# A blocked triangular inverse in an RWKV scan: its levels in two stretches of the pipeline instead of one

## The chip, the cores and the metric

The kernel runs on one core of one Trainium2 chip. The metric is device time in microseconds: the median of the runs shown. A profile is one further execution, recorded by the hardware profiler. Engines are named as the profile names them: PE (TensorE; PEld its weight loads), DVE (VectorE), ACT (ScalarE), POOL (GpSimd), SP (the queue that issues most transfers).

## The reference, cut to what matters

The model is a stack: a sparse attention mixer, an MLP, an RWKV-7 mixer, an MLP, and then a second block (gated FFN, convolution and mLSTM mixer, gated FFN) on 512 tokens of width 1024, all in float32. The change lies in the RWKV-7 mixer, whose recurrence runs over time for each of 16 heads of 64:

```python
def step(state, inp):
    r_t, w_t, k_t, v_t, kk_t, b_t = inp
    sa = jnp.einsum('bhvk,bhk->bhv', state, -kk_t)
    state = (state * w_t[:, :, None, :] + sa[..., None] * b_t[:, :, None, :]
             + v_t[..., None] * k_t[:, :, None, :])
    y = jnp.einsum('bhvk,bhk->bhv', state, r_t)
    return state, y
_, y = lax.scan(step, state0, (tm(rh), tm(wh), tm(kh), tm(vh), tm(kk), tm(bh)))
```

Around it stand projections for r, k and v, low-rank products for the decay w, the rate a and the gate g, a normalisation over each head, and an output projection.

## The kernel before

**The scan in chunks.** The 512 tokens are cut into 4 chunks (NB) of 128 (P). Inside a chunk the recurrence is solved at once: with Gram products of the decayed a, b, k and r, the sum over `sa` is a unit lower-triangular system, whose inverse is built by doubling: seven levels (LEVELS), block sizes 1 to 64. Two heads (u = 0, 1) form a pair of 128 rows, and there are 8 pairs (KT).

**One pair's work.** `head(j)` prepares: PE makes the decay and rate products (L1862, L1863), ACT the tanh and exponentials, DVE a scan (L2064) and some 16 more operations; PE adds three small products (`kn`, `bonus`, `vt`). `first(j)` is the first Gram (L1892), whose masked copy is the triangle `k.LT` (`cut`, L2127). `rest(j)` turns b and k on PE, and makes three more Grams and their masked copies `k.GM`. `invert(j)` runs the levels on `k.IX`, which begins as the identity, copied there by POOL (L2305). A level is: PE multiplies the even blocks of X by the odd rows of the triangle (`lx`, L1928; for levels 1 to 5 POOL has copied these rows into one of three buffers `k.LC`, L2312); DVE masks the result (`mx`, L2145); meanwhile ACT copies the odd columns of X (L2248), PE transposes them (L1938) and ACT copies that back (L2254); PE multiplies both (`xm`, L1950), and DVE adds the result to X (`inv`, L2157). A level is done in two halves of two chunks each. At the end PE turns X (L1958) and ACT keeps it (`k.XT`, L2261). `states(j)` then goes through the four chunks: product `rh`, copy by ACT, product with X (`sa`), copy, products for the next state and the output `y`, and DVE makes the next state; last come the head means (L2006) and the sum of squares (L2009).

**The order.** Every engine runs a fixed list, written by the same generators. In stretch j, `core_order` interleaves two lists step by step (`spread`): `first(j)` and `invert(j)`, 45 steps, and `states(j-1)`, `rest(j)`, `head(j+1)`, 33 steps one after the other. There are nine stretches; the last interleaves `states(7)` with seven of the eight gate products (L2029, L2030). Buffers that outlive a stretch (`k.AT`, `k.BK`, `k.GM`, and the state factors) are double. The PSUM has eight banks, taken in turn by `take`, which waits for the release of what held the bank before; one is kept for the variances.

**What surrounds it.** `load_pieces` issues weight pieces of 1 MB on SP into three buffers `k.raw`, in turn; `cut_hi` (ACT, L466) and `cut_lo` (POOL, L497) split each into two parts for the three products of `mm3` (L514 to L516). Ahead of the scan stand the pieces of v, r and k; after it the gate piece `g2` (not split) and four pieces `rwkv_wo`. `rwkv_out_scalar` cuts the first two of these and then makes the operands of the output projection. The residual stream is `k.X`, 128 x 8 x 512; it isn't read or written between the norm ahead of the RWKV mixer and its output projection. In the scan's scope the operand buffers are given up and their room is used by `core_memory`.

Of the kernel before, what the change touches and what calls it, by code (L numbers as in the profile page):

```python
# [13 lines left out]
P = 128  # L14
# [141 lines left out]
class Signals:  # L156


    def __init__(self, new):
# [8 lines left out]
        self.mix_loaded = new("mix_consts_loaded", 16)  # L168
        self.stored = new("stored", 16)
# [1387 lines left out]
def rwkv_sync(k, mlp_stage):  # L1557
    k.sp.wait_ge(*k.s.linear.at((mlp_stage, KT - 1)))
    for n, (dst, name) in enumerate(((k.WA[:, :, 0:HD], "rwkv_w1"), (k.WA[:, :, HD:P], "rwkv_a1"), (k.G1, "rwkv_g1"))):
        k.sp.dma_start(dst, k.io[name][0].rearrange("(k p) n -> p k n", p=P)).then_inc(  # L1560
            *k.s.low_loaded.tick(*(["all"] if n == 2 else [])))


def low_wa_tensor(k):
    pe, s = k.pe, k.s
    pe.wait_ge(*s.low_loaded.at("all"))
    for c, at in ((W_, 0), (A_, HD)):
        out = take(k, ("low", c), s.low_act, c, keep=True)
# [140 lines left out]
def rwkv_scalar(k, mlp_stage):  # L1709
# [7 lines left out]
    for g in range(2):  # L1717
        for k0 in range(0, KT, 4):
            cut_hi(k, k.turn("act", "v") + 1)
            was, low = low, low + 4 * low_steps(g, k0)  # L1720
            for c, end, out, fn in ((W_, 8, k.TW, ACT.Tanh), (A_, 16, k.TA, ACT.Copy)):
                if was < end <= low:
                    act.wait_ge(*s.low.at((c, KT - 1)))
                    act.activation(out[:, :], k.bank["low", c][0:HD, :], fn).then_inc(*s.low_act.tick(c))
# [52 lines left out]
def core_memory(k, ctx):  # L1777
    sb = lambda n, sh: k.sb(n, sh, F32, ctx)
    k.W2 = sb("rw_w2a2", [HD, 2, D])
    k.const_scan = k.constants("scan", ctx)  # L1780
    k.AT = [sb(f"rw_at{i}", [P, T]) for i in range(2)]
# [12 lines left out]
    k.PM, k.PE_ = [sb(f"rw_mid{i}", [P, NB]) for i in range(2)], [sb(f"rw_end{i}", [P, NB]) for i in range(2)]  # L1794
# [24 lines left out]
def spread(a, steps_a, b, steps_b):  # L1819

    done = 0
    for n in range(steps_a):
        next(a, None)
        while done * steps_a < (n + 1) * steps_b:
            next(b, None)
            done += 1
    for _ in chain(a, b):
        pass


FIRST, INVERT, STATES, REST, HEAD, GATES = 1, 6 * LEVELS + 2, 3 * NB + 2, 4, 15, 2 * (KT - 1)


def core_order(head, first, invert, states, rest, gates):
# [4 lines left out]
    for j in range(KT + 1):  # L1839
# [1060 lines left out]
```

## Time and profile before

| | us |
|---|---|
| median of 3 runs | 2907.42 (2899.21 to 2911.61) |
| the profiled execution | 2908.89 |
| its span, first to last instruction | 2907.3 |
| the scan: from the first triangle's mask to the last gate product | 865.45 to 1332.90 |

The span is shorter than the execution by what lies around the instructions. Busy times are unions on an engine; a matmul counts from its issue until its modelled end, so that a busy PE may still be waiting. PEclk is the granted TensorE clock as a share of full speed.

### The profile page before, as it was taken

Reading aid. Unit: us, or ns where it says so; the run is one execution under the profiler, and the core shown is the slowest. Engines: PE = TensorE matmul, PEld = TensorE weight load, DVE = VectorE, ACT = ScalarE, POOL = GpSimd, SP = SyncE. Lnnn points to the kernel's source line nnn. Section 1 sums busy time; section 2 is a strip of 40 time slices with the busy share of each in tenths; the row PEclk is TensorE's granted clock in tenths of the full one; section 3 lists DMA queues with packets and bytes.
Section 4 is the critical chain, followed back from the end, with each engine's and each line's share of the span. In section 5 each row is a group of like instructions: output and inputs, shape, how many; then the busy total and the mean of one; then the engine's idle time right before and its main releaser. Section 6 shows DMA issues by size and latency. Waiting matters only on the chain.

```text
span 2907.3 us, 32586 instructions
## 1 busy us (share of the span) xinstructions
PE 2685.2 (92%) x13134; PEld 2042.6 (70%) x13134; DVE 1087.1 (37%) x1914; ACT 885.4 (30%) x1321; POOL 1005.2 (35%) x399
## 2 busy tenths in 40 slices
PE   8989999988988889998999998999979988799997
PEld 6757788875656667665788886888857624588885
DVE  3763411227524554445411305212243534521124
ACT  3353422322332322333331423222232232322221
POOL 6575344441220000002344342444444311344441
PEclk9999999999986876888999999999979987799998
DMA  4201232231110000001223232233213200132320
GB/s 137 67 21 59 87 102 88 101 117 59 58 49 1 1 1 1 1 1 58 87 101 95 93 102 73 87 102 102 74 64 102 73 0 29 58 101 90 99 94 37
DMA packets 124669, 194.41 MB, mean 67 GB/s; under 512 B 9077, under 2 KB 55626, under 8 KB 124522
## 3 DMA queue, kind: packets, MB, share of 16 engines
q1 hardware_dynamic: 123264, 189.12, 20.4%
q10 hardware_dynamic: 1258, 3.21, 0.4%
q8 instruction: 107, 1.75, 0.3%
q14 instruction: 40, 0.33, 0.0%
HBM read 190.21 MB, written 2.10 MB: 66 GB/s over the span
## 4 chain that ended last, share of the span: by engine, by line
PE 81%; DVE 11%; issue 3%; ACT 3%; POOL 1%; DMA 0%; DVEq 0%; ACTq 0%; SPq 0%; POOLq 0%
PE bank L514 21%; PE bank L515 20%; PE bank L516 20%; PE bank L1950 2%; PE bank L1928 1%; PE bank L1938 1%; PE bank L2549 1%; DVE h_lo L611 1%; PE bank L2550 1%; PE bank L1892 1%; DVE score L908 1%; POOL prob L1030 1%; PE bank L1982 1%; DVE top L905 1%; DVE ssq L643 1%
## 5 line engine op out<-in xcount | busy, mean ns | idle before, releaser
L497 POOL TENSOR_TENSOR w_lo<-raw,w_hi 128x2048 fp32r<-128x2048 f32 (+2 forms) x174 | 789.9, 4540 | 1281.0 <-ACT w_hi L466 1281.0
L514 PE MATMUL bank<-h_hi,w_lo 128*128 128x512 f32 x1832 | 735.0, 401 | 43.1 <-DVE h_lo L611 32.1
L515 PE MATMUL bank<-h_lo,w_hi 128*128 128x512 f32 x1832 | 721.6, 394 | 0.0
L516 PE MATMUL bank<-h_hi,w_hi 128*128 128x512 f32 x1832 | 721.2, 394 | 0.0
L466 ACT ACTIVATE w_hi<-raw 128x2048 fp32r<-128x2048 f32 (+2 forms) x174 | 327.3, 1881 | 797.6 <-PE bank L516 797.6
L514 PEld LDWEIGHTS bank<-h_hi,w_lo 128*128 128x128 f32 x1832 | 348.4, 190 | 154.1 <-DVE h_lo L611 37.8
L515 PEld LDWEIGHTS bank<-h_lo,w_hi 128*128 128x128 f32 x1832 | 349.2, 191 | 74.0 <-issue 3.8
L516 PEld LDWEIGHTS bank<-h_hi,w_hi 128*128 128x128 f32 x1832 | 348.9, 190 | 74.1
L514 PE MATMUL bank<-u_hi,w_lo 128*128 128x512 f32 x512 | 199.2, 389 | 0.0
L515 PE MATMUL bank<-u_lo,w_hi 128*128 128x512 f32 x512 | 199.2, 389 | 0.0
L516 PE MATMUL bank<-u_hi,w_hi 128*128 128x512 f32 x512 | 199.2, 389 | 0.0
L514 PE MATMUL bank<-f_hi,w_lo 128*128 128x512 f32 x352 | 137.1, 390 | 2.8 <-POOL w_lo L497 2.8
L515 PE MATMUL bank<-f_lo,w_hi 128*128 128x512 f32 x352 | 136.9, 389 | 0.0
L516 PE MATMUL bank<-f_hi,w_hi 128*128 128x512 f32 x352 | 136.9, 389 | 0.0
L1390 DVE TENSOR_TENSOR scratch<-bank,diag 128x512 f32<-128x512 f32 x44 | 30.4, 692 | 281.4 <-PE bank L516 281.4
L514 PEld LDWEIGHTS bank<-u_hi,w_lo 128*128 128x128 f32 x512 | 96.1, 188 | 20.0
L515 PEld LDWEIGHTS bank<-u_lo,w_hi 128*128 128x128 f32 x512 | 96.1, 188 | 20.0
L516 PEld LDWEIGHTS bank<-u_hi,w_hi 128*128 128x128 f32 x512 | 96.1, 188 | 19.9
L1287 DVE TENSOR_TENSOR u_lo<-scratch,u_hi 128x512 fp32r<-128x512 f32 x64 | 70.4, 1100 | 87.3 <-ACT u_hi L1313 87.3
L2157 DVE TENSOR_TENSOR rw_x<-rw_x,bank 128x128 f32<-128x128 f32 x224 | 53.5, 283 | 121.9 <-PE bank L1950 120.9
L1282 DVE SCALAR_TENSOR_TENSOR scratch<-bank,diag 128x512 f32<-128x512 f32 x64 | 43.8, 684 | 143.4 <-PE bank L516 143.4
L1236 DVE TENSOR_TENSOR x_t<-bank,x_t 128x512 f32<-128x512 f32 x32 | 22.0, 688 | 178.8 <-PE bank L516 178.8
(361 smaller groups left out, 3421.7 us busy)
## 6 DMA issues: line engine op xcount, KB each, us to landing
raw<-in_w_ffn_in SPq DMA_DIRECT2D x88, 512.0 KB, 4.7
raw<-in_mlp_w_up SPq DMA_DIRECT2D x32, 1024.0 KB, 5.5
raw<-in_mlp_w_down SPq DMA_DIRECT2D x32, 1024.0 KB, 5.1
raw<-in_w_ffn_out SPq DMA_DIRECT2D x20, 1024.0 KB, 5.0
raw<-in_rwkv_w_rkv SPq DMA_DIRECT2D x12, 1024.0 KB, 5.1
raw<-in_w_mix_in SPq DMA_DIRECT2D x12, 1024.0 KB, 5.1
raw<-in_dsa_w_in SPq DMA_DIRECT2D x8, 1024.0 KB, 5.3
raw<-in_dsa_w_o SPq DMA_DIRECT2D x8, 512.0 KB, 6.0
```

The costliest lines, as they stand in the source:

```text
L466: act.activation(k.Wh[w][:, 0:n], raw[:, 0:n], ACT.Copy).then_inc(*s.w_hi.tick(i))
L497: pool.tensor_tensor(k.Wl[w][:, 0:n], raw[:, 0:n], k.Wh[w][:, 0:n], ALU.subtract).then_inc(*s.w_lo.tick(i))
L514: pe.matmul(out, wl, xh, start=first, stop=False)
L515: pe.matmul(out, wh, xl, start=False, stop=False)
L516: return pe.matmul(out, wh, xh, start=False, stop=last)
L611: k.dve.scalar_tensor_tensor(out=k.Hl[:, j, :], in0=k.X[:, j, :], scalar=gain, in1=k.Hh[:, j, :], op0=ALU.mult, op1=ALU.subtract).then_inc ...
L643: engine.tensor_tensor(ssq[:, :], ssq[:, :], k.squares[slot][:, :], ALU.add).then_inc(*adder.tick((stage, j, g)))
L1282: dve.scalar_tensor_tensor(out=u[:, :], in0=k.bank[("up", l, g), o][:, :], scalar=0.0, in1=k.rb, op0=ALU.max, op1=ALU.mult).then_inc(*s.up ...
L1287: dve.tensor_tensor(k.Ul[:, o, :], u[:, :], k.Uh[:, o, :], ALU.subtract).then_inc(*s.u_lo.tick((l, g, o)))
L1390: dve.tensor_tensor(slot(f), b, k.rb, ALU.mult).then_inc(*s.up_scaled.tick((tag, g, f)))
L1950: mm = pe.matmul(outs[u][:, t * HD:t * HD + HD], xt, k.MX[hs, 2 * half + t, :], start=True, stop=True)
L2157: dve.tensor_tensor(x, x, k.bank["xm", j, lv, half, u][:, 0:2 * HD].rearrange("p (c n b) -> p c n b", c=2, b=1 << lv), ALU.add).then_inc(* ...
```

## The change

The levels of pair j are cut at SPLIT = 4. Levels 0 to 3 run in stretch j, beside the preparation of pair j+1; levels 4 to 6 and the turn run in stretch j+1; `states(j)` moves to stretch j+2. There are ten stretches. Three lists are interleaved by `weave`, each evenly over the stretch: low levels (13 steps), high levels (11), and states, rest and head (33) in the order of before. The five first gates run in stretch 8, two in stretch 9. A level is no longer done in halves: one step covers all four chunks. `k.LT`, `k.IX` and the level buffers become double, `k.AT`, `k.BK`, `k.GM` and the state factors triple. Room for the third `k.GM` and `k.BK` is `k.X`, which SP stores to memory ahead of the mixer and reads back after the last state; room for the second `k.LT` and `k.IX` is a weight buffer, so that the second `rwkv_wo` piece is loaded after the scan, behind the read of X. POOL copies odd rows for both pairs, in a written order. The inputs of the decay and rate products share one tile, tanh(w) on rows 0 to 63 and a on rows 64 to 127.

```diff
+    k.sp.wait_ge(*k.s.x.at((mlp_stage, KT - 1)))
+    k.sp.dma_start(k.io["x_kept"], k.X[:, :, :]).then_inc(*k.s.x_kept.tick("x"))
+
+def core_sync(k):
+
+    k.sp.wait_ge(*k.s.state_mm.at(("end", KT - 1)))
+    k.sp.dma_start(k.X[:, :, :], k.io["x_kept"]).then_inc(*k.s.x_back.tick("x"))
...
-    k.BK = [sb(f"rw_bk{i}", [P, 2, NB, P]) for i in range(2)]
-    k.GM = [[sb(f"rw_g{i}{u}", [P, 3, NB, P]) for u in range(2)] for i in range(2)]
-    k.LT = sb("rw_lt", [P, NB, 2, P])
+    kept = k.X[:, :, :].rearrange("p k t -> p (k t)")
+    k.BK = [sb(f"rw_bk{i}", [P, 2, NB, P])[:, :, :, :] for i in range(2)] + [
+        kept[:, 6 * T:8 * T].rearrange("p (x c t) -> p x c t", x=2, c=NB)]
+    k.GM = [[sb(f"rw_g{i}{u}", [P, 3, NB, P])[:, :, :, :] for u in range(2)] for i in range(2)] + [
+        [kept[:, 3 * u * T:3 * (u + 1) * T].rearrange("p (n c t) -> p n c t", n=3, c=NB) for u in range(2)]]
+    slot = k.raw[([p[0] for p in k.pieces].index("g2") + 2) % 3][:, :]
+    spare = [slot[:, i * 2 * T:(i + 1) * 2 * T].rearrange("p (c u t) -> p c u t", c=NB, u=2) for i in range(2)]
+    k.LT = [sb("rw_lt", [P, NB, 2, P])[:, :, :, :], spare[0]]
+    k.IX = [sb("rw_x", [P, NB, 2, P])[:, :, :, :], spare[1]]
...
+def weave(*parts):
+
+    for _, n in sorted(((i + 0.5) / steps, n) for n, (_, steps) in enumerate(parts) for i in range(steps)):
+        next(parts[n][0], None)
+    for part, _ in parts:
+        for _ in part:
+            pass
+
+SPLIT = 4
+FIRST, LOW, HIGH, STATES, REST, HEAD = 1, 3 * SPLIT, 3 * (LEVELS - SPLIT) + 2, 3 * NB + 2, 4, 15
+
+def core_order(head, first, levels, turn, states, rest, gates):
 
 
     for _ in head(0):
         pass
-    for j in range(KT + 1):
-        one, steps = (chain(first(j), invert(j)), FIRST + INVERT) if j < KT else (gates(), GATES)
-        other = chain(states(j - 1) if j else (), rest(j) if j < KT else (), head(j + 1) if j + 1 < KT else ())
-        spread(one, steps, other, STATES * (j > 0) + REST * (j < KT) + HEAD * (j + 1 < KT))
-
-
...
-        pe.matmul(w[:, :], k.W2[:, 0, js], k.TW[:, :], start=True, stop=True)
-        pe.matmul(a[:, :], k.W2[:, 1, js], k.TA[:, :], start=True, stop=True).then_inc(*s.lora.tick(j))
+        pe.matmul(w[:, :], k.W2[0:HD, js], k.TWA[0:HD, :], start=True, stop=True)
+        pe.matmul(a[:, :], k.W2[HD:P, js], k.TWA[HD:P, :], start=True, stop=True).then_inc(*s.lora.tick(j))
...
+    def levels(j, first, last):
+
+        x = k.IX[j % 2]
+        for lv in range(first, last):
+            if lv:
+                pe.wait_ge(*s.inv.at((j, lv - 1)))
+            else:
+                pe.wait_ge(*s.masked.at((j, 1, 0)))
+                pe.wait_ge(*s.ident_put.at(j))
+            if 0 < lv < LEVELS - 1:
+                pe.wait_ge(*s.l_odd.at((j, lv)))
+            out = take(k, ("lx", j, lv), s.mx, (j, lv))
+            for t in range(NB):
+                for u in range(2):
+                    mm = pe.matmul(out[HD * u:HD * u + HD, t * HD:t * HD + HD], odd_rows(k, j, lv, u, t),
+                                   blocks(x[:, t, u, :], lv, 0), start=True, stop=True)
+            mm.then_inc(*s.lx.tick((j, lv)))
+            yield
+            if lv:
+                out = take(k, ("xt", j, lv), s.xt, (j, lv))
+                pe.wait_ge(*s.x_odd.at((j, lv)))
+                for t in range(NB):
+                    mm = pe.transpose(out[:, t * P:t * P + P], k.XO[lv >= SPLIT][:, t, :, :].rearrange("p u t -> p (u t)"), c("ident"))
+                mm.then_inc(*s.x_turned.tick((j, lv)))
+            yield
+            outs = [take(k, ("xm", j, lv, u), s.inv, (j, lv, u)) for u in range(2)]
+            pe.wait_ge(*s.mx.at((j, lv)))
+            if lv:
+                pe.wait_ge(*s.xt.at((j, lv)))
+            for t in range(NB):
+                for u in range(2):
+                    hs = slice(HD * u, HD * u + HD)
+                    xt = k.XC[lv >= SPLIT][hs, t, :] if lv else c("odd_rows")[hs, :]
+                    mm = pe.matmul(outs[u][:, t * HD:t * HD + HD], xt, k.MX[lv >= SPLIT][hs, t, :], start=True, stop=True)
+            mm.then_inc(*s.xm.tick((j, lv)))
+            yield
+
+    def turn(j):
+        pe.wait_ge(*s.inv.at((j, LEVELS - 1)))
...
+    def levels(j, first, last):
+        for lv in range(first, last):
+            dve.wait_ge(*s.lx.at((j, lv)))
+            dve.tensor_tensor(k.MX[lv >= SPLIT][:, :, :], by_chunk(k.bank["lx", j, lv][:, 0:NB * HD]),
+                              c(f"level{lv}").unsqueeze(1).to_broadcast([P, NB, HD]), ALU.mult).then_inc(*s.mx.tick((j, lv)))
+            yield
+            yield
+            dve.wait_ge(*s.xm.at((j, lv)))
+            if lv:
+                dve.wait_ge(*s.x_turned.at((j, lv)))
+            for u in range(2):
+                x = k.IX[j % 2][:, :, u, :].rearrange("p c (n h b) -> p c n h b", h=2, b=1 << lv)[:, :, :, 0, :]
+                dve.tensor_tensor(x, x, k.bank["xm", j, lv, u][:, 0:NB * HD].rearrange("p (c n b) -> p c n b", c=NB, b=1 << lv),
+                                  ALU.add).then_inc(*s.inv.tick((j, lv, u), *([(j, lv)] if u else [])))
+            yield
+
...
+    def levels(j, first, last):
+        for lv in range(first, last):
+            if lv:
+                act.wait_ge(*s.inv.at((j, lv - 1)))
+                act.activation(k.XO[lv >= SPLIT][:, :, :, :].rearrange("p c u (n b) -> p (c u n) b", b=1 << lv),
+                               level_column(k.IX[j % 2], lv, 1), ACT.Copy).then_inc(*s.x_odd.tick((j, lv)))
+            yield
+            if lv:
+                act.wait_ge(*s.x_turned.at((j, lv)))
+                act.activation(k.XC[lv >= SPLIT][:, :, :], k.bank["xt", j, lv][:, :], ACT.Copy).then_inc(*s.xt.tick((j, lv)))
+            yield
+            yield
+
...
 def core_gpsimd(k):
     pool, s = k.pool, k.s
     pool.wait_ge(*s.linear.at(("rwkv_k", KT - 1)))
-    pool.memset(k.LT[:, :, :, :], 0.0).then_inc(*s.cleared.tick())
+    pool.wait_ge(*s.x_kept.at("x"))
     for i in range(2):
+        pool.memset(k.LT[i], 0.0).then_inc(*s.cleared.tick())
+    for i in range(3):
         for u in range(2):
-            pool.memset(k.GM[i][u][:, :, :, :], 0.0).then_inc(*s.cleared.tick(*(["all"] if (i, u) == (1, 1) else [])))
-    for j in range(KT):
+            pool.memset(k.GM[i][u], 0.0).then_inc(*s.cleared.tick(*(["all"] if (i, u) == (2, 1) else [])))
+
+    def odd(j, lv, free):
+
+        if free:
+            pool.wait_ge(*s.lx.at(free))
+        pool.tensor_copy(k.LC[LC_OF[lv]].rearrange("p c u (n b) -> p (c u n) b", b=1 << lv),
+                         level_column(k.LT[j % 2], lv, 1)).then_inc(*s.l_odd.tick((j, lv)))
+
+    for j in range(KT + 1):
+        if j < KT:
+            if j > 1:
+                pool.wait_ge(*s.x_turned.at((j - 2, LEVELS, 1)))
+            pool.tensor_copy(k.IX[j % 2].rearrange("p c u t -> p (c u) t"),
+                             k.c("ident").unsqueeze(1).to_broadcast([P, 2 * NB, P])).then_inc(*s.ident_put.tick(j))
+            pool.wait_ge(*s.masked.at((j, 1, 0)))
+            odd(j, 1, (j - 1, 3) if j else None)
         if j:
...
+            odd(j - 1, 4, (j - 2, 5) if j > 1 else None)
+        if j < KT:
+            odd(j, 2, (j - 1, 2) if j else None)
+        if j:
+            odd(j - 1, 5, (j - 1, 4))
+        if j < KT:
+            odd(j, 3, (j, 1))
...
+    dve.wait_ge(*s.x_back.at("x"))
...
-            load_pieces(k, len(k.pieces))
+            load_pieces(k, [p[0] for p in k.pieces].index("g2") + 2)
...
+                core_sync(k)
+            load_pieces(k, len(k.pieces))
```

The waits and indices of the other functions follow: `j % 2` becomes `j % 3` for the triple buffers, and waits on pair j-2 become waits on j-3.

## Rows read from the trace of the kernel before

**Rows 1.** The page: busy time by engine, and the chain that ended last.
```profile
PE 2685.2 (92%) x13134; PEld 2042.6 (70%) x13134; DVE 1087.1 (37%) x1914; ACT 885.4 (30%) x1321; POOL 1005.2 (35%) x399
...
PE 81%; DVE 11%; issue 3%; ACT 3%; POOL 1%; DMA 0%; DVEq 0%; ACTq 0%; SPq 0%; POOLq 0%
```

**Rows 2.** Windows of the scan, a row for each stretch shown, busy us.
```profile
core 0: us, PE busy (x) PEld busy (x) DVE busy (x) ACT busy (x) POOL busy (x), PEclk, DMA share, GB/s
865.45:914.54 49.09, 42.85 (x344) 30.76 (x342) 26.57 (x70) 14.50 (x35) 4.25 (x6) 0.61 0.01 1
...
969.46:1024.16 54.70, 49.20 (x432) 37.01 (x432) 28.24 (x75) 17.68 (x48) 4.24 (x6) 0.81 0.01 1
1024.16:1078.80 54.64, 49.17 (x432) 36.97 (x432) 28.26 (x76) 17.69 (x48) 4.24 (x6) 0.81 0.01 1
1078.80:1140.29 61.49, 56.50 (x432) 42.55 (x432) 28.36 (x76) 17.79 (x48) 4.25 (x6) 0.69 0.01 1
1140.29:1201.72 61.43, 56.54 (x432) 42.61 (x432) 28.35 (x75) 17.78 (x48) 4.25 (x6) 0.69 0.01 1
...
1256.34:1300.40 44.06, 39.87 (x400) 33.37 (x401) 17.91 (x58) 13.34 (x40) 2.99 (x5) 0.81 0.01 1
1300.40:1332.90 32.50, 29.16 (x127) 13.64 (x125) 3.53 (x7) 11.01 (x24) 0.00 (x0) 1.00 0.00 1
sum 467.45, PE 421.61 PEld 310.83 DVE 217.81 ACT 145.17 POOL 32.72; mean PE 46.85 PEld 34.54 DVE 24.20 ACT 16.13 POOL 3.64
```

**Rows 3.** Waits in the scan: us in total, times, the longest.
```profile
DVE rw_x L2157 <- PE bank L1950: 120.9, 69, 4.8
...
PE bank L1928 <- DVE rw_lt L2127: 10.7, 8, 1.5
```

**Rows 4.** Groups by shape in the scan: busy us, mean ns, idle before.
```profile
L2157 DVE TENSOR_TENSOR rw_x<-rw_x,bank 128x128 f32<-128x128 f32 x224 | 53.5, 283 | 121.9 <-PE bank L1950 120.9
...
L2248 ACT ACTIVATE rw_x_odd<-rw_x 128x256 f32<-128x256 f32 x96 | 38.2, 413 | 43.6 <-DVE rw_x L2157 43.6
...
L2254 ACT ACTIVATE rw_xt_odd<-bank 128x256 f32<-128x256 f32 x96 | 36.2, 382 | 55.3 <-PE bank L1938 53.3
...
L2145 DVE TENSOR_TENSOR rw_mx<-bank,const_rwkv 128x128 f32<-128x128 f32 x112 | 31.3, 287 | 35.0 <-PE bank L1928 34.1
...
L2064 DVE TENSOR_TENSOR_SCAN scratch<-const_scan,scratch 128x512 f32<-128x512 f32 x8 | 10.0, 1252 | 0.0
...
L2261 ACT ACTIVATE rw_xt<-bank 128x512 f32<-128x512 f32 x16 | 8.7, 595 | 18.3 <-PE bank L1958 18.3
...
L2116 DVE TENSOR_TENSOR scratch<-scratch,bank 128x512 f32<-128x512 f32 x8 | 5.5, 682 | 0.1
```

**Rows 5.** Timeline of the third stretch: start, us, operation, count, idle before.
```profile
966.52 1.08 PE L1958 MATMUL bank<-const_core,rw_x 128*128 128x128 f32 x8 [0.23 <-DVE rw_x L2157]
...
967.52 1.16 PE L1892 MATMUL bank<-rw_at,rw_bt 64*128 64x128 f32 x16
...
970.75 0.46 PE L1928 MATMUL bank<-rw_x,rw_lt 128*64 128x64 f32 x8 [1.48 <-DVE rw_lt L2127]
970.76 0.65 POOL L2312 COPY ssq_gained<-rw_lt 128x512 f32<-128x512 f32 x1 [1.84 <-DVE rw_lt L2127]
...
986.29 1.11 PE L1950 MATMUL bank<-rw_mx,rw_xt_odd 64*128 64x64 f32 x16
...
994.79 0.66 PE L1906 MATMUL bank<-const_core,rw_bt 128*128 128x128 f32 x4
```

**Rows 6.** Timeline of the scan's end, and one row of the transfer list.
```profile
1327.16 1.12 PE L2006 MATMUL bank<-rw_r,const_rwkv 128*128 128x512 f32 x2
...
1333.40 3.70 ACT L466 ACTIVATE w_hi<-raw 128x2048 fp32r<-128x2048 f32 x2
...
1345.38 0.63 ACT L2359 ACTIVATE h_hi<-scratch 128x512 fp32r<-128x512 f32 x1 [8.28 <-DVE scratch L2346]
...
raw<-in_rwkv_w_o SPq DMA_DIRECT2D x4, 1024.0 KB, 5.0
```

More of the change, by code:

```diff
@@ L1720, in rwkv_scalar @@
             was, low = low, low + 4 * low_steps(g, k0)
-            for c, end, out, fn in ((W_, 8, k.TW, ACT.Tanh), (A_, 16, k.TA, ACT.Copy)):
+            for c, end, rows, fn in ((W_, 8, slice(0, HD), ACT.Tanh), (A_, 16, slice(HD, P), ACT.Copy)):
                 if was < end <= low:
                     act.wait_ge(*s.low.at((c, KT - 1)))
-                    act.activation(out[:, :], k.bank["low", c][0:HD, :], fn).then_inc(*s.low_act.tick(c))
+                    act.activation(k.TWA[rows, :], k.bank["low", c][rows, :], fn).then_inc(*s.low_act.tick(c))
             if (g, k0) == (1, 0):
@@ L1812, in grams @@
 def grams(k, j):
-    i = j % 2
+    i = j % 3
     return ((k.BT, k.AT[i], "s_lt_t"), (k.BT, k.R[:, j, :], "s_le_t"),
             (k.K[:, j, :], k.AT[i], "s_lt_t"), (k.K[:, j, :], k.R[:, j, :], "s_le_t"))
[L1819 to L1831, printed above, removed]
@@ L1845, in odd_rows @@
-def odd_rows(k, lv, u, ch):
+    for j in range(KT + 2):
+        parts = []
+        if j < KT:
+            parts.append((chain(first(j), levels(j, 0, SPLIT)), FIRST + LOW))
+        if 0 < j <= KT:
+            parts.append((chain(levels(j - 1, SPLIT, LEVELS), turn(j - 1)), HIGH))
+        if j >= KT:
+            parts.append((gates(*((0, 5) if j == KT else (5, KT - 1))), 10 if j == KT else 4))
+        parts.append((chain(states(j - 2) if j > 1 else (), rest(j) if j < KT else (), head(j + 1) if j + 1 < KT else ()),
+                      STATES * (j > 1) + REST * (j < KT) + HEAD * (j + 1 < KT)))
+        weave(*(p for p in parts if p[1]))
@@ L1962, in states @@
     def states(j):
-        i = j % 2
         for ch in range(NB):
@@ L1981, in states @@
                 hs = slice(HD * u, HD * u + HD)
-                mm = pe.matmul(out[:, hs], k.XT[i][:, ch, u, :], k.RH[:, hs], start=True, stop=True)
+                mm = pe.matmul(out[:, hs], k.XT[j % 2][:, ch, u, :], k.RH[:, hs], start=True, stop=True)
             mm.then_inc(*s.state_mm.tick(("sa", j, ch)))
@@ L2010, in states, with gates @@
                   stop=(j == KT - 1)).then_inc(*s.varied.tick(j))
-    def gates():
-        for j in range(KT - 1):
+    def gates(first, last):
+        for j in range(first, last):
             gate_tile_tensor(k, j)
@@ L2016, in gates @@
             yield
-    core_order(head, first, invert, states, rest, gates)
+    core_order(head, first, levels, turn, states, rest, gates)
     gate_tile_tensor(k, KT - 1)
@@ L2185, in states, with gates @@
         yield
-    def gates():
-        for _ in range(2 * (KT - 1)):
+    def gates(first, last):
+        for _ in range(2 * (last - first)):
             yield
-    core_order(head, first, invert, states, rest, gates)
+    core_order(head, first, levels, turn, states, rest, gates)
     dve.wait_ge(*s.rw_root.at("var"))
@@ L2281, in states, with gates @@
         yield
-    def gates():
-        for j in range(KT - 1):
+    def gates(first, last):
+        for j in range(first, last):
             gate_tile_scalar(k, j)
@@ L2287, in gates @@
             yield
-    core_order(head, first, invert, states, rest, gates)
+    core_order(head, first, levels, turn, states, rest, gates)
     act.wait_ge(*s.varied.at(KT - 1))
```

147 lines of the change are left out of this document (38 added, 109 removed).

## The prediction

> **What bounds the kernel now.** The totals come first [rows 1]: PE is busy 92% of the span and 81% of the chain that ended last is PE's, so other engines matter only where PE waits for them. But that is an average. The change touches one stage, the scan of the rwkv mixer, so the second view is that stage cut at the instants at which the mask of a pair's first Gram begins: nine stretches, 467.45 us together [rows 2]. The reader is to see three things there. The six full stretches (the second to the seventh, four of them in the rows) hold the same instructions, 432 matmuls in each, and yet four last some 54.7 us and two some 61.5; the granted clock differs, 0.81 against 0.69. Transfers are idle (1 GB/s), so no load is late inside. And DVE is busy 28 of 55 us, ACT 18, POOL 4: nothing but PE is near full, and PE's own figure contains the waits inside pipelined matmuls.
>
> Third, the waits in the stage [rows 3]: DVE sits 121 us waiting for the level updates, idle time of an engine that is not the bound; what PE itself waits for is small and falls at one place, the mask of the new triangle (10.7 us over 8 pairs). So the stage is a lockstep: PE works through a fixed list, for part of the time at half clock, and DVE's part of the preparation runs nearly back to back at the end of each stretch.
>
> **What half a clock costs.** With two levels (1.2 and 2.4 GHz) a mean of 0.81 is 38% of a stretch at the lower one, and 0.69 is 62%. So 54.70 us contain 20.8 us of low time and 61.49 contain 38.1: 17.3 us more of it, 6.79 us longer, 0.39 us for each us spent low. With that each stretch has a length at full clock: the first 49.09 - 0.39 x 38.3 = 34.2, the full ones 46.6 each, the eighth 37.5, the last 32.5 (it had 1.00). Sum 383.8; the clock costs the other 83.6 us, and low time is 46% of the stage.
>
> **The change part by part, at full clock.**
>
> *Merging the halves.* DVE's 28 additions of 283 ns and 14 maskings of 287 a pair become 14 and 7 of twice the width. Width 256 is not in the rows; between 283 ns at 128 and 682 ns at 512 [rows 4] a line gives 416 (bounds 283 and 566, one pass or two). DVE saves 11.9 - 8.7 = 3.2 us a pair (bounds 0 and 6). ACT's 12 copies of 413 and 12 of 382 become 6 and 6; at 512 columns the trace has 595 ns from PSUM, and I take 625 for the strided one: 9.5 - 7.3 = 2.2 us. PE's instructions stay. A level's own chain gets longer, since no half starts while the other is under way: copy 0.63, four transposes 0.66, copy 0.60, update 1.11 [rows 5], two additions 0.83, and 0.05 between them: some 4.1 us.
>
> *Two stretches for the levels.* A full stretch now holds four levels of pair j (3.1 + 3 x 4.1 = 15.4 us of chain), three of pair j-1 with its turn (some 14), the states of j-2, the rest of j and the preparation of j+1. Neither chain comes near 46 us, so the levels don't set the length. They hardly did before: seven half-chains of 2.6 us are 18. What sets it is the other list, which still runs in its order.
>  - States: from the first level product (970.75) to the end of the sum of squares (994.9) they took 24 us, with some 10 us low, so 20 at full clock. State copies now meet fewer small operations on DVE, but wider ones; I take 18.
>  - Rest: 994.9 to 1001.6 before; I take 6.
>  - Preparation: DVE's own 11.8 us (most of 0.68, the scan 1.25), three merged levels (3.8), two masks still to cut (1.5), the next triangle's two (1.4), back to back but for 2: 20.5.
>  - A new wait: POOL copies the odd rows of level 4 of j-1 behind those of level 1 of j, and both behind the mask of j. PE's first high product stands third in its list, so PE stands there 0.65 + 0.61 = 1.25 us longer (the first of the two copies is in [rows 5]); queued behind it are the second state product of j-2 and everything after. And the turn, which filled this place, is gone from it: DVE has 0.83 + 0.68 + 0.68 + 1.5 us and 1.4 us of masks ahead, POOL 1.25, PE in that time 1.8 us of products. Its gap of 1.48 us [rows 5] grows to some 4.5.
>
> Sum of a full stretch: 18 + 6 + 20.5 + 1.3 = 46, against 46.6. In itself it gains nearly nothing; bounds 42 and 50, two us either way for the states and for the preparation.
>
> *The ends.* Before: one stretch without states, six full ones, one without preparation, one of states and gates. After: ten, five of them full. The first has no states and four levels for seven: DVE's 26.6 us lose seven levels of 1.7 and gain four of 1.25, 19.7, and of the 7.6 us without DVE four sevenths stay: 24. The second adds three levels (3.8), waits (3) and the POOL copies: 32. Then 5 x 46 = 230. The eighth has no preparation, but its last levels and the turn run on alone: 34. A chain of states alone is 12.1 us: the last stretch, 32.5, less 5.7 after its mean product begins [rows 6], less seven gates of 2.1. So the ninth is 12.1 + 5 x 2.1 + 4 for the part of three levels that fills no wait = 27, and the tenth 12.1 + 2 x 2.1 + 5.7 = 22. Sum 369, against 383.8.
>
> *Clock.* The share of low time is taken, stretch by stretch, from its likeness before: the first 75%, the second 50%, the five full ones 42% (between 38 and 62, nearer to the four), the eighth 35%, the last two none. A length at full clock is divided by 1 - 0.39 x share: 33.9 + 39.8 + 275 + 39.4 + 27 + 22 = 437. That is 30 us less.
>
> *Decay and rate products.* The second now reads rows 64 to 127. Before, four instructions of some 0.43 us run one behind the other. Gram pairs, which alternate between the halves of the rows, take 1.16 us for 16 instructions of 128 columns, where 8 on all 128 rows take 1.08 [rows 5]: two at a time. Bounds 0 and 0.43 us a pair; I take 0.25, 2 us in all. The Trainium skill (TensorE: Matmul & The Clock Gate, "The mechanism", under row and column tiling) says that matmuls on different row groups overlap; by it the whole 0.43 would go, 3.4 us instead of 2.
>
> *Putting X by.* X (2,048 KB) is stored behind the low-rank loads on SP's queue and read back after the last state. 1,024 KB land in 5.0 us [rows 6], so some 10 us each. The store stands ahead of the fourth v piece, while three are loaded; POOL waits for it 190 us later: nothing. The read, and the second output piece that is moved behind it, would land by 1325 + 15 = 1340. ACT, which cuts both output pieces ahead of the operands, would end at 1342 instead of 1337.1; its next job comes at 1345.38 [rows 6]. Hidden; each us beyond 1345 would cost one.
>
> *Clearing and banks.* POOL clears a triangle and two Gram sets more, 3.7 us, and ends near 852; the first mask is at 865.45. Hidden. PSUM's seven turning banks are taken 60 times a stretch instead of 87: no new wait.
>
> Together 32 us. The profiled execution took 2908.9 us (span 2907.3), 1.5 above the median of the three shown, 2907.4: 2908.9 - 32 - 1.5 = 2875.
>
> **Rivals.** *The clock stays down* (the other side). PE's longer gap at each stretch's start and its thin work in the preparation could leave the stage as the fifth and sixth stretches were, 62% low: 369 / (1 - 0.39 x 0.62) = 487 us, 19 more, 2926. For it: every stretch but the last had low time, the thin first one most (0.61). Against: four of six full ones stayed at 0.81, and the ninth and tenth are like the last (1.00). It is slower by 14.5 us from 60% on. The Trainium skill (TensorE: Matmul & The Clock Gate, "What's actually happening") calls the low clock the default, which activity releases; the 0.61 of the thin first stretch and the 1.00 of the last agree.
>
> *Two chains fill PE's waits.* If independent levels keep PE at work and low time falls to 20%, 369 / 0.922 = 400, 67 less: 2840. For it: PE idles 5.5 us in 54.7 [rows 2]. Against: the preparation is DVE's, back to back.
>
> *It gives nothing.* Two more turnovers and the POOL wait eat the ends: at 50 us, a full stretch's upper bound, the sum is 389 at full clock and 461 at the same shares, 6 less, 2901.
>
> **How the numbers follow.** About 0.5% (14.5 us) is what a measurement of this kernel can tell from no change. Forecast (15 to 50 less, 2857 to 2893): 0.46. Two chains: 0.2. Nothing: 0.2. Clock down: 0.14. So faster 0.66, same 0.2, slower 0.14. The range leaves out a tenth on each side: from 2836, beyond the second rival's time, to 2922, short of the first's.
>
> **What would show it.** Five full stretches of 53 to 57 us at 0.77 to 0.82; the last two together near 49; additions of 0.42 us; the first high product released by POOL, some 1.3 us after the mask's end. It is wrong if full stretches fall under 50 us, if 0.69 is their rule, or if ACT waits for the second output piece past 1345.

## The result, and the profile after

The changed kernel takes 2923.98 us (median of 17 runs, 2908.96 to 2944.93); the kernel before took 2907.51 beside it (17 runs). The ratio is 1.0063, with a 95% interval of 1.0039 to 1.0086: slower, by 0.6%. The profiled execution has a span of 2923.3 us against 2907.3, so 16.0 more.

The scan of the changed kernel, cut again where the mask of a pair's first Gram begins (windows, a row for each stretch; the last two rows but the sum are the two stretches of gates and states):

```profile
core 0: us, PE busy (x) PEld busy (x) DVE busy (x) ACT busy (x) POOL busy (x), PEclk, DMA share, GB/s
871.41:902.94 31.53, 24.20 (x224) 18.32 (x222) 20.54 (x39) 8.58 (x15) 3.85 (x4) 0.72 0.00 1
902.94:937.42 34.48, 28.47 (x336) 23.93 (x336) 23.05 (x48) 11.37 (x21) 4.80 (x6) 0.81 0.01 2
937.42:995.30 57.88, 46.72 (x432) 37.02 (x432) 25.74 (x54) 15.93 (x35) 4.03 (x6) 0.76 0.01 1
995.30:1060.16 64.86, 53.83 (x432) 42.64 (x432) 25.75 (x55) 15.93 (x35) 4.02 (x6) 0.66 0.00 1
...
1254.71:1296.00 41.29, 37.81 (x427) 30.70 (x428) 16.49 (x38) 13.03 (x30) 4.16 (x7) 0.92 0.01 1
1296.00:1325.00 29.00, 26.81 (x204) 16.75 (x203) 5.43 (x14) 10.38 (x24) 0.00 (x0) 1.00 0.00 1
1325.00:1353.20 28.20, 23.01 (x105) 11.53 (x104) 5.61 (x7) 7.12 (x17) 0.00 (x0) 0.82 0.30 111
sum 481.79, PE 402.35 PEld 308.76 DVE 199.87 ACT 130.14 POOL 32.93; mean PE 40.23 PEld 30.88 DVE 19.99 ACT 13.01 POOL 3.29
```

Beside [rows 2] the reader sees the loss at once. The scan takes 481.8 us where it took 467.45, so 14.3 of the 16.0 are here. (It also begins 6.0 us later, at 871.41; two versions of the kernel before, among the experiments, have the same list ahead of the scan and begin at 868.6 and 871.3, so this need not be the change's. What follows the scan is 4.3 us shorter.) Four of the five full stretches last 64.9 us (the row shown and three like it) at a clock of 0.66; before, four of six lasted 54.7 at 0.81 and two 61.5 at 0.69. Their work shrank, as meant: DVE is busy 25.75 us instead of 28.3, ACT 15.9 instead of 17.7, PE still has its 432 matmuls.

Cut where the clock steps, one of these stretches of the changed kernel looks so (windows, same columns):

```profile
995.30:998.25 2.95, 0.27 (x9) 0.30 (x11) 1.32 (x3) 0.00 (x0) 1.56 (x3) 1.00 0.00 0
998.25:1028.97 30.72, 28.55 (x187) 23.50 (x183) 4.96 (x14) 4.72 (x14) 1.42 (x3) 0.50 0.00 1
1028.97:1042.62 13.65, 10.66 (x142) 8.21 (x140) 9.18 (x18) 5.31 (x10) 0.00 (x0) 1.00 0.00 1
1042.62:1056.27 13.65, 10.69 (x62) 7.47 (x63) 7.17 (x16) 3.87 (x7) 0.00 (x0) 0.50 0.01 1
1056.27:1060.16 3.89, 3.65 (x44) 3.15 (x43) 3.12 (x7) 2.03 (x4) 1.04 (x1) 1.00 0.00 0
```

The lower level (1.2 GHz, half of 2.4) holds for 30.72 us and again for 13.65, 44.4 of 64.9. Ahead of the first of these PE is busy 0.27 of 2.95 us. The timeline shows what it stands for there, and what it stands for just as the second begins:

```profile
995.30 1.32 DVE L2155 COPY_PREDICATED raw<-const_rwkv,bank 128x512 f32<-128x512 int32 x2
996.69 0.63 POOL L2332 COPY ssq<-raw 128x512 f32<-128x512 f32 x1 [3.24 <-DVE raw L2155]
997.26 0.62 POOL L2332 COPY diag<-rw_lt 128x512 f32<-128x512 f32 x1
...
997.98 0.93 PE L1958 MATMUL bank<-rw_x,diag 128*64 128x64 f32 x16 [2.92 <-issue]
...
1043.05 0.63 ACT L2251 ACTIVATE scratch<-scratch 128x512 f32<-128x512 f32 x1 [1.37 <-DVE scratch L2100]
...
1044.63 1.06 ACT L2277 ACTIVATE rw_xt_odd<-bank 128x512 f32<-128x512 f32 x2
...
1045.35 3.68 PE L1977 MATMUL bank<-rw_mx,rw_xt_odd 64*128 64x64 f32 x32 [3.50 <-ACT rw_xt_odd L2277]
```

*The first gap.* The product at 997.98 is the first high one (level 4 of the pair before). It reads `diag`, POOL's copy at 997.26, which stands in POOL's list behind the level 1 copy of the new pair, and that one behind the mask of 995.30. PE stands 2.92 us, for a mask that this product does not need. (The row names no releaser, only "issue"; that it is POOL's copy follows from the operand and from the first experiment.) *The second gap.* ACT's two copies of transposes (levels 2 and 6, L2277) stand in its list behind three exponentials, the first of which waits for DVE until 1043.05; PE stands 3.50 us for them. It is idle from 1041.85 on, and the clock steps down at 1042.62 already, so what stands ahead of this gap may have its part in that.

Last, the merged operations (groups by shape in the scan) and the scan's end (timeline):

```profile
L2181 DVE TENSOR_TENSOR rw_x<-rw_x,bank 128x256 f32<-128x256 f32 x56 | 20.9, 416 | 37.0 <-PE bank L1977 36.9
L2172 DVE TENSOR_TENSOR rw_mx<-bank,const_rwkv 128x256 f32<-128x256 f32 x56 | 23.1, 420 | 58.5 <-PE bank L1958 58.5
L2272 ACT ACTIVATE rw_x_odd<-rw_x 128x512 f32<-128x512 f32 x24 | 15.1, 630 | 13.5 <-DVE rw_x L2181 13.5
```

```profile
1343.36 0.34 SPq L1571 DMA_DIRECT2D x_t<-x_kept  x1
...
1353.70 3.70 ACT L468 ACTIVATE w_hi<-raw 128x2048 fp32r<-128x2048 f32 x2
...
1365.68 0.63 ACT L2398 ACTIVATE h_hi<-scratch 128x512 fp32r<-128x512 f32 x1 [8.27 <-DVE scratch L2384]
```

The widths cost what the sum took for them (416 ns, 625 ns). ACT's second cut of an output piece ends at 1357.4, 8 us before it is next needed: putting X by is hidden.

### The profile page after: what moved, and what is told of

Read it like the earlier page. It is cut to its first block, busy times and chain, and to the rows that moved or that the text cites. A ratio compares the mean times of both kernels' runs of the same rounds, so it can differ in the third digit from the quotient of the medians.

```text
span 2923.3 us, 32071 instructions
## 1 busy us (share of the span) xinstructions
PE 2664.6 (91%) x13134; PEld 2041.8 (70%) x13134; DVE 1067.5 (37%) x1746; ACT 871.8 (30%) x1225; POOL 1009.4 (35%) x402
## 4 chain that ended last, share of the span: by engine, by line
PE 81%; DVE 11%; issue 4%; ACT 3%; POOL 1%; DMA 0%; DVEq 0%; SPq 0%; ACTq 0%; POOLq 0%
PE bank L516 21%; PE bank L517 20%; PE bank L518 20%; PE bank L1977 2%; PE bank L1958 1%; DVE h_lo L613 1%; PE bank L2588 1%; PE bank L2589 1%; PE bank L2010 1%; DVE score L910 1%; POOL prob L1032 1%; PE bank L1921 1%; PE bank L1966 1%; DVE top L907 1%; DVE ssq L645 1%
## 5 line engine op out<-in xcount | busy, mean ns | idle before, releaser
L516 PEld LDWEIGHTS bank<-h_hi,w_lo 128*128 128x128 f32 x1832 | 348.7, 190 | 155.8 <-DVE h_lo L613 38.7
L1977 PE MATMUL bank<-rw_mx,rw_xt_odd 64*128 64x64 f32 x768 | 65.0, 329 | 19.5 <-ACT rw_xt_odd L2277 19.5
```

The costliest lines, as they stand in the source:

```text
L516: pe.matmul(out, wl, xh, start=first, stop=False)
L1977: mm = pe.matmul(outs[u][:, t * HD:t * HD + HD], xt, k.MX[lv >= SPLIT][hs, t, :], start=True, stop=True)
```

## The experiments

The theory: the change moves a wait on PE to the head of the list (and puts another into the preparation), and these gaps start time at the lower clock. The rival: the new schedule is longer in itself, by its waits and its longer chains, and the low clock only goes with it. Ratios are against the kernel before, run on the same chip each time; low time is worked out from a row as 2 x (1 - PEclk) x length.

**POOL's copy ahead of the mask.**

```diff
     for j in range(KT + 1):
+        if j:
+            odd(j - 1, 4, (j - 2, 5) if j > 1 else None)
         if j < KT:
...
-        if j:
-            odd(j - 1, 4, (j - 2, 5) if j > 1 else None)
```

> The changed kernel, but POOL copies the odd rows of level 4 of the pair before ahead of its wait for the new triangle's mask, so that the first high product (third in PE's list of a stretch) no longer stands 2.92 us for it. Theory 'the gap sets the clock': the low time that begins at the end of this gap (30.7 of 64.9 us) shrinks to the 20.5 us of the kernel before or less; full stretches 52 to 57 us at 0.77 or more, the whole 2855 to 2880 us. Rival 'the schedule is longer in itself': the clock stays at 0.66 to 0.70 and a stretch gets shorter by the gap alone, 2 to 3 us; eight stretches, 2900 to 2908 us.

Measured: 2847.83 us, ratio 0.977 (0.974 to 0.980). A full stretch of it (window):

```profile
1132.72:1181.62 48.90, 40.51 (x440) 31.74 (x437) 25.63 (x54) 15.83 (x35) 3.97 (x6) 0.90 0.01 2
```

One copy in another place takes 76 us off the changed kernel's median, 16 in a full stretch, of which the gap itself is 2.92. This is the theory's case, and more of it than it said (2855 was its lower bound): the five full stretches stand between 0.86 and 0.90, so that low time falls from 44 us to between 10 and 14.

**A filler in the gap.** Work is added and no wait taken away:

```diff
         for lv in range(first, last):
+            if lv == SPLIT:
+                for _ in range(3):
+                    pe.matmul(k.bank["var"][HD:P, :], c("ident")[:, 0:HD], k.const_rwkv[:, 0:T], start=True, stop=True)
```

> The changed kernel with three more matmuls of 512 columns (their result is not used) ahead of the first high product, in the gap of 2.92 us in which PE stands for POOL's copy. No wait is taken away. Theory 'the gap sets the clock': PE has work in the gap, the low time that begins at its end shrinks, full stretches 54 to 58 us at 0.76 or more, the whole 2870 to 2890 us although PE does some 25 us more work. Rival 'the schedule is longer in itself': full stretches stay at 64.9 us or get up to 1 us longer, the clock stays at 0.66, the whole 2922 to 2935 us.

Measured: 2882.36 us, ratio 0.989 (0.984 to 0.993). Two of its full stretches, and the filler itself on PE:

```profile
991.95:1045.12 53.17, 44.59 (x439) 33.64 (x438) 25.74 (x55) 15.82 (x35) 4.04 (x6) 0.87 0.00 1
1045.12:1103.48 58.36, 50.15 (x439) 37.69 (x438) 25.76 (x55) 15.83 (x35) 4.03 (x6) 0.77 0.01 1
```

```profile
1103.17 2.79 PE L1950 MATMUL bank<-const_rwkv,const_core 128*64 128x512 f32 x6
```

The rival can't explain that 2.8 us more work in a stretch make it 6 to 13 us shorter. But the theory doesn't explain all of it either. In the two stretches of 58 us there is low time that doesn't begin at the filled gap, nor at any other: it begins 13.9 us into the stretch, and PE hadn't waited longer than 0.7 us since the start.

```profile
1058.98:1072.63 13.65, 13.18 (x87) 9.94 (x86) 2.93 (x7) 2.24 (x7) 0.61 (x1) 0.50 0.01 2
```

**The same filler where PE has work** (`lv == SPLIT + 1`), as a control:

> The changed kernel with the same three extra matmuls ahead of the next high product (level 5, in the midst of the states), where PE has work anyway; the gap of 2.92 us stays. Theory 'the gap sets the clock': nothing is gained, PE does up to 6 us more work in each of eight stretches at half clock, the clock stays under 0.72; the whole 2930 to 2970 us. Rival 'more work for PE anywhere lifts the clock': as with the filler in the gap, full stretches at 0.76 or more, the whole 2870 to 2900 us.

Measured: 2936.11 us, ratio 1.012 (1.008 to 1.016). Two of its full stretches:

```profile
998.17:1064.07 65.90, 54.73 (x438) 41.21 (x438) 25.75 (x55) 15.93 (x35) 4.02 (x6) 0.72 0.00 1
1064.07:1124.57 60.50, 49.35 (x438) 38.03 (x438) 25.74 (x54) 15.93 (x35) 4.03 (x6) 0.77 0.00 1
```

The total is the theory's. The clock isn't quite: 0.71 to 0.78, where it said under 0.72. So more work for PE behind the gap does shorten the low time (27 to 38 us in a full stretch instead of 44), but costs more than it buys; the same work in the gap pays.

**A gap in between**, with POOL's copy early, but the product waiting on PE for the new mask:

```diff
+            if lv == SPLIT and j + 1 < KT:
+                pe.wait_ge(*s.masked.at((j + 1, 1, 0)))
```

> POOL's level 4 copy ahead of the mask, but the first high product waits on PE for the new triangle's mask (not for POOL): a gap of about 1.6 us, between none and 2.92. Theory 'the gap sets the clock', by degrees: low time begins at this gap again, 10 to 20 us more in a stretch than without it; full stretches 53 to 58 us at 0.75 to 0.82, the whole 2870 to 2900 us. Rival 'what counts is POOL's work and its order, not the gap on PE': stretches of 50 to 52 us at 0.86 or more, the whole 2850 to 2862 us.

Measured: 2902.41 us, ratio 0.999 (0.997 to 1.002). Two full stretches, and PE's wait over four of them (us, times, longest):

```profile
1004.34:1066.93 62.59, 53.11 (x432) 41.59 (x432) 25.73 (x54) 15.94 (x35) 3.98 (x6) 0.67 0.00 1
1066.93:1123.99 57.06, 47.32 (x432) 36.93 (x432) 25.77 (x55) 15.82 (x35) 3.98 (x6) 0.76 0.01 1
```

```profile
PE bank L1960 <- issue: 6.7, 4, 1.7
```

The rival named here is out: POOL's list is that of the version with its copy ahead, and 1.7 us on PE cost 55 us in all. "By degrees" doesn't fit either: three of the full stretches (0.65 to 0.67) are as low as with 2.92 us, the other two (0.76 and 0.84) are not, and the time is a little over what the theory gave.

**The kernel before with a longer gap:** its first level product waits for POOL's second copy too.

```diff
                     pe.wait_ge(*s.ident_put.at(j))
+                    pe.wait_ge(*s.l_odd.at((j, 2)))
```

> The kernel before, with its first level product of each pair also waiting for POOL's second copy, so that PE's gap at the start of a stretch grows from 1.5 us to some 2.8 us and nothing else changes. Theory 'the gap sets the clock': the stretches that stood at 0.81 fall to 0.66 to 0.70 and last 61 to 65 us, the whole 2935 to 2965 us. Rival 'a gap costs its own length': eight stretches of 1.3 us more at the old clock, 2912 to 2920 us.

Measured: 2920.89 us, ratio 1.003 (1.001 to 1.005), at the rival's upper bound and well below the theory's 2935. PE's wait over six stretches, and one of them:

```profile
PE bank L1929 <- POOL diag L2313: 16.9, 6, 2.9
```

```profile
1093.92:1151.94 58.02, 51.54 (x432) 39.17 (x432) 28.38 (x75) 17.68 (x48) 4.22 (x6) 0.76 0.01 1
```

The gap doubled from 1.5 [rows 3] to 2.9, yet the stretches average 58.1 us at 0.76 to 0.77, where the six of before averaged 57.0. Here the gap grew by 1.4 us and a stretch by 1.2: it cost about its own length. So the theory is corrected: among gaps of 1.5 to 2.9 us the length has counted for little; what is left of the theory is whether there is one.

**The gap of before, filled.** That correction says that the kernel before pays for its own 1.48 us as well:

```diff
+                if (lv, half) == (0, 0):
+                    for _ in range(2):
+                        pe.matmul(k.bank["var"][HD:P, :], c("ident")[:, 0:HD], k.const_rwkv[:, 0:T], start=True, stop=True)
```

> The kernel before (one stretch for all levels, in halves) with two extra matmuls of 512 columns ahead of the first level product, in its own gap of 1.48 us, which is waiting for the new triangle's mask. No wait is taken away. Theory 'a gap starts low time, whatever the schedule': the low time that starts at this gap (10 us in the stretches at 0.81) goes, full stretches 50 to 54 us at 0.85 or more, the whole 2870 to 2892 us. Rival 'this gap is too short to matter, only those of 2.9 and 3.5 us of the changed kernel do': stretches as before or up to 0.5 us longer, the whole 2905 to 2915 us.

Measured: 2872.17 us, ratio 0.985 (0.982 to 0.988). Its full stretches are alike; one of them:

```profile
1021.36:1072.61 51.25, 47.52 (x437) 34.81 (x437) 28.37 (x76) 17.72 (x48) 4.25 (x6) 0.87 0.00 1
```

Two useless matmuls in a gap of 1.5 us make the kernel before 1.5% faster. The rival (too short to matter) is out. That it is the place and not only the added work was tested on the changed kernel alone, where the same work elsewhere cost time.

**The second gap.** ACT's exponentials two steps later in its list, so that the copies of transposes go ahead of them:

```diff
-        yield
-        yield
+        for _ in range(4):
+            yield
         if j:
             act.wait_ge(*s.prep.at(("rt", j - 1)))
         act.wait_ge(*s.prep.at(("w2", j)))
         act.activation(E1, DC, ACT.Exp).then_inc(*s.exps.tick(("e1", j)))
...
-        for _ in range(11):
+        for _ in range(9):
```

> The changed kernel with ACT's three exponentials of the preparation two steps later in its list, so that the two copies of the transposes (levels 2 and 6) no longer stand behind them; POOL's order is that of the changed kernel. PE's second gap of a stretch (3.50 us, behind the copies) should fall to 1.5 us or less. Theory 'each gap starts its own low time': the 13.7 us low from this gap go, those from the gap at the stretch's start (30.7) stay; full stretches 56 to 60 us at 0.74 to 0.78, the whole 2885 to 2900 us. Rival 'only the gap at the stretch's start counts, the other low time is the thin preparation's': the clock of 0.66 stays and a stretch gets shorter by 2 to 3 us; 2903 to 2912 us.

Measured: 2903.56 us, ratio 0.999 (0.996 to 1.002), 20 below the changed kernel: the rival's time, but with stretches of 54.5 and 61.5 us at 0.78 and 0.67 that neither said. Two neighbouring stretches of it, from the gap to the end of the low time behind it:

```profile
994.21:997.10 2.89, 0.21 (x7) 0.25 (x9) 1.32 (x3) 0.00 (x0) 1.51 (x3) 1.00 0.00 0
997.10:1027.82 30.72, 28.52 (x188) 23.47 (x185) 4.84 (x13) 4.73 (x14) 1.47 (x3) 0.50 0.00 1
```

```profile
1055.78:1058.54 2.76, 0.08 (x3) 0.11 (x5) 1.32 (x3) 0.00 (x0) 1.38 (x3) 1.00 0.00 0
1058.54:1072.19 13.65, 12.52 (x82) 10.73 (x82) 1.84 (x5) 1.98 (x6) 0.99 (x2) 0.50 0.01 1
```

The same list and nearly the same gap, and the low time behind it is 30.72 us in two full stretches and 13.65 in three. The low time in the preparation only fell from 13.65 to 10.24 us; PE still waits there once for 1.3 us, for `rw_x_odd`. So this run doesn't show that the second gap has low time of its own.

**Both gaps removed**, the two edits together, and once more beside the version with the first alone:

> POOL's level 4 copy ahead of the mask and the exponentials later, together: neither gap is left. Theory 'each gap starts its own low time': the full stretches stand at 0.95 or more and last 43 to 46 us, the whole 2812 to 2830 us. Rival 'the thin preparation is low in any case': some 13 us of each stretch stay low, stretches of 46 to 49 us at 0.86 to 0.90, the whole 2833 to 2848 us.

> The version with POOL's level 4 copy ahead of the mask again, beside the two that follow, in more rounds. Measured before at 2847.8 us; the low time that is left begins at the gap of 3.50 us behind ACT's exponentials. 2840 to 2855 us.

> The version with both gaps removed again, in more rounds. Theory 'each gap starts its own low time': it stays below the one with one gap removed by 10 us or more, 2825 to 2840 us. Rival 'the second gap only moves the low time, to the gates and the output projection behind the scan': both are within 7 us of each other.

Measured: 2834.13 us, ratio 0.978 (0.973 to 0.983); the second time 2840.98, ratio 0.977 (0.973 to 0.981), beside 2849.44, ratio 0.980 (0.976 to 0.984), for one gap removed. Its rows:

```profile
976.21:1020.80 44.59, 37.76 (x440) 29.75 (x437) 25.29 (x54) 15.82 (x35) 3.97 (x6) 0.96 0.01 1
...
1159.15:1260.22 101.07, 92.53 (x730) 61.97 (x725) 26.55 (x59) 30.50 (x70) 3.55 (x6) 0.85 0.08 30
```

In the second profile, of which these rows are, the full stretches are 44.2 to 46.2 us at 0.89 to 0.96, nearly what the theory said (in the first one of them was 51.7). But the last 101 us of the scan hold more low time than the version with one gap removed had there (89.1 us at 1.00 in its first profile, 93.6 us at 0.94 in its second). Between the two versions 8.5 us are left, between the bounds of both theories, and the intervals overlap. Both beat the kernel before by some 2%.

**The halves merged, in one stretch as before,** without and with the exponentials later:

```diff
-    for j in range(KT + 2):
+    for j in range(KT + 1):
...
-            parts.append((chain(first(j), levels(j, 0, SPLIT)), FIRST + LOW))
-        if 0 < j <= KT:
-            parts.append((chain(levels(j - 1, SPLIT, LEVELS), turn(j - 1)), HIGH))
+            parts.append((chain(first(j), levels(j, 0, LEVELS), turn(j)), FIRST + LOW + HIGH))
```

> The changed kernel with all seven merged levels and the turn in one stretch again (nine stretches, as before): the halves are still merged, the two stretches and the third buffers' use are gone. Theory 'the gap sets the clock': the gap is that of the kernel before (1.5 us), so full stretches are at 0.75 or more and DVE's and ACT's savings show: 51 to 55 us, the whole 2885 to 2905 us. Rival 'a merged level is too thin, no half runs beside the other': the stretches are as long as in the changed kernel whatever the gap, 62 to 66 us, the whole 2915 to 2940 us.

> The merged levels in one stretch of nine, with the exponentials two steps later. Theory 'two stretches fill PE's waits in the preparation': here one pair's chain of levels still leaves gaps of about 1 us at each level, and low time stays; full stretches 49 to 52 us, the whole 2862 to 2880 us. Rival 'the two stretches bring nothing, what helps is merging and the order of ACT's list': full stretches 45 to 47 us, as with both gaps removed, the whole 2828 to 2845 us.

Measured: 2878.41 us, ratio 0.988 (0.985 to 0.992), and 2864.83, ratio 0.985 (0.980 to 0.990). Neither rival holds: the merged levels aren't too thin, and one stretch doesn't come to the 45 us of two. (The first expectation took the gap of before, 1.5 us; PE waits 0.8 us for the mask in both.) A full stretch of each; then, of the latter, its low time and the longest of PE's waits in the full stretches:

```profile
1124.65:1175.49 50.84, 41.92 (x433) 31.62 (x433) 26.78 (x53) 15.91 (x35) 4.91 (x6) 0.87 0.01 1
```

```profile
1014.23:1065.39 51.16, 44.35 (x433) 33.86 (x433) 26.80 (x54) 16.12 (x35) 4.91 (x6) 0.83 0.01 1
...
1046.98:1064.05 17.07, 15.45 (x92) 11.02 (x92) 10.73 (x22) 5.03 (x9) 0.00 (x0) 0.50 0.01 1
```

```profile
PE bank L1975 <- ACT rw_xt_odd L2275: 10.8, 12, 1.0
```

No single wait here is longer than 1.0 us, and still each full stretch has 17 us low; in the one shown they begin at the third of three waits of 0.8 to 1.0 us that follow each other closely. So one long gap isn't the only thing that low time goes with.

| kernel | PE's gap at the start / in the preparation, us | full stretches, us | median, us |
|---|---|---|---|
| before | 1.5 / 1.1 | 54.7, 61.5 | 2907.5 |
| changed | 2.9 / 3.5 | 57.9, 64.9 | 2924.0 |
| filler elsewhere | 2.9 / 3.5 | 60.5 to 65.9 | 2936.1 |
| second gap removed | 2.9 / 1.3 | 54.5, 61.5 | 2903.6 |
| between | 1.7 / 3.5 | 53.3 to 63.7 | 2902.4 |
| filler | filled / 3.5 | 51.8 to 58.4 | 2882.4 |
| first gap removed | none / 3.5 | 48.4 to 50.1 | 2847.8 |
| both removed | none / 1.3 | 44.2 to 46.2 | 2841.0 |
| before, filled | filled / 1.1 | 51.2 to 51.4 | 2872.2 |
| before, longer gap | 2.9 / 1.1 | 58.0 to 58.5 | 2920.9 |
| merged, one stretch | 0.8 / 1.8 to 2.2 | 50.8 to 53.9 | 2878.4 |
| the same, exponentials later | 0.8 / 1.0 | 50.8 to 51.2 | 2864.8 |

The medians come from several chips; the kernel before took 2907.5 to 2916.5 beside them.

## Why the prediction was wrong

The forecast was 2875 us in a range that ended at 2922; the time is 2924, and it went the other way. What came about is the first rival, *The clock stays down* (2926, at 62% low; the four stretches measured 68%). That its number fits so well is in part luck: by the rows the whole stage was 52% low, not 62%, and it was 14.5 us longer at full clock than the 369 that the rival took; with 369 and 52% it would have given some 2903.

**The step that failed: *Clock*.** "The share of low time is taken, stretch by stretch, from its likeness before: ... the five full ones 42%." It measured 68% in four of them and 48% in the fifth. The prediction had the cause in hand: it saw that PE's gap would grow (to some 4.5 us; it is 2.92), priced it at 1.3 us of length, and left the clock as it was. Its own sign of being wrong came, full stretches at 0.69 or less as the rule (0.66). The experiments show that low time follows such a gap (POOL's copy moved, the wait put back, the gap filled, the filler elsewhere), so the share isn't the stage's to inherit; the order of the lists changes it.

**The sum at full clock: 369 taken, 383.5 measured** (the rows above, each less 0.39 x its low time), so no less than before (383.8). Of the 14.5 us, 7.6 are in the full stretches (47.5 on average against 46) and 6.9 at the ends, most of that in the eighth (38.7 against 34). The stage of 481.8 us is thus 383.5 + 98.3 for the clock, where the prediction had 369 + 68: two thirds of the miss are the clock's, one third is length.

**The terms of a full stretch.** With the first gap removed a stretch is 45.1 at full clock (48.90 less 0.39 x 9.8), where the sum without its POOL wait was 44.7. So the length at full clock was right but for that wait, which is 2.5 us instead of 1.3 (47.6 less 45.1). Inside it two errors cancel, which is luck: the states were too small (18 taken; from the first high product to the end of the sum of squares it was 21.0, all at full clock) and the preparation too large by 2 (22.2 measured from the decay products to the stretch's end at 1181.62, 10.2 of it low).

```profile
1132.41 0.69 PE L1958 MATMUL bank<-raw,diag 128*64 128x64 f32 x16
...
1152.39 1.03 PE L2037 MATMUL bank<-rw_square,const_rwkv 128*16 128x512 f32 x2 [1.01 <-ACT rw_square L2303]
...
1159.38 0.59 PE L1891 MATMUL bank<-rw_tanh_w_a,rw_w2a 64*128 64x512 f32 x1
```

The second gap isn't in the prediction at all: ACT's list was costed by its durations, not by its order. The waits of before could have led there. The prediction says that PE's own waiting falls at one place, the mask (10.7 us); the same view has more of it at the transposes, behind ACT's copies:

```profile
PE bank L1938 <- ACT rw_x_odd L2248: 12.3, 19, 2.1
```

**The price of half a clock, right.** In the version with the second gap removed two stretches with the same instructions differ by 7.05 us (61.57 and 54.52) and by 17.07 us of low time: 0.41 against 0.39.

**Merging the halves, right** in its widths, but what it saves isn't what it gains. With the products on row halves it is worth 1.2% in one stretch, and nearly all of that is the clock: by the rows, low time in the scan falls from some 214 us to 123. At full clock the stretch of 50.84 us shown for it is 45.7, 0.9 below the 46.6 of before, and that much the row halves alone save on PE; how the fall in low time divides between the merging and the shorter wait for the mask (0.8 us for 1.5) was not tested. The two stretches bring another 0.8 to 1.1% once PE doesn't stand at their start: 2878.4 with one and 2847.8 with two; 2864.8 and 2841.0 with the exponentials later.

**Decay and rate products, too small.** On the two halves of the rows two matmuls start within 0.01 us of each other, and the pairs follow 0.43 us apart, so four instructions take 0.87 us less. I took 0.25 a pair, within bounds of 0 and 0.43; even the upper bound was half of what overlapping gives, since both products have two instructions each. Over 8 pairs this is 5 us more than the sum had, if all of PE's time there counts.

```profile
1037.24 0.59 PE L1891 MATMUL bank<-rw_tanh_w_a,rw_w2a 64*128 64x512 f32 x1
...
1037.25 0.59 PE L1892 MATMUL bank<-rw_tanh_w_a,rw_w2a 64*128 64x512 f32 x1
...
1037.68 0.59 PE L1891 MATMUL bank<-rw_tanh_w_a,rw_w2a 64*128 64x512 f32 x1
```

**Putting X by, clearing, banks: hidden,** as forecast.

**What stays open.** What starts low time where PE has had no long wait, as in the filler's stretches of 58 us and in the merged levels. Why the low time behind one and the same gap lasts 30.72 us in some stretches and 13.65 in others, and why the changed kernel had the long form in all four steady stretches. And why, with both gaps removed, low time comes back at the gates: the list there is that of the version with one gap removed, and PE's waits are the same (1.0 us for the square at 1222.98, 0.4 us at 1225.01), yet only with both removed does the clock fall at that place. Nothing was run to tell these apart.

## What to carry to other kernels

Before a reordering is priced by its length, list the places where PE will stand, and ask of each whether the instruction at the head of its list needs what it waits for; here a copy that stood behind a foreign wait on POOL cost 76 us, 16 in a stretch for a gap of 2.92. Where the granted clock is below 1.00 in a stage that PE bounds, look for its gaps first: moving one copy ahead, or even two unused matmuls in the gap, paid more than the whole restructuring was meant to. A share of low time must not be carried over from the kernel before when the gaps change, and even behind the same gap it came in two sizes here.

## What the runs showed of the hardware

A gap of 1.5 us cost the kernel before low time in every full stretch: with it filled (by two matmuls of 512 columns), low time is 10 to 13 us, where it was 21 in four of them and 38 in two. In the version with the second gap removed the low time behind a gap came in two sizes, 13.65 and 30.72 us with the same instructions, and in the kernel before too, 10.24 and 27.31:

```profile
1026.36:1036.60 10.24, 10.24 (x66) 8.79 (x67) 2.26 (x8) 1.11 (x4) 0.87 (x2) 0.50 0.01 2
...
1080.97:1108.28 27.31, 27.08 (x164) 21.69 (x163) 5.04 (x18) 5.84 (x19) 2.12 (x4) 0.50 0.01 1
```

The two sizes lie 17.07 us apart in both kernels, and PE's busy share is over nine tenths in either. The Trainium skill (TensorE: Matmul & The Clock Gate, "A second HAM failure mode: psum-queue depth-cycling") tells of another kernel (bf16, 512 columns) in which short idles between groups of matmuls make the clock swing between its levels and cost throughput; the gaps of 1.5 and 1.7 us here, with low time behind them, agree.
